# Feed-forward of a two-layer hybrid step: seven block products for a pair of up-projection tiles, down-projections over 512 features

**Profiler page.** The page is one execution under the profiler, slowest core; times in us unless marked ns, Lnnn a source line. Parts: engine busy times, 40 slices in busy tenths (PEclk is TensorE's granted clock), DMA queues, the critical chain, the costliest instruction groups (busy, mean ns, idle before and its releaser), DMA issues.

```text
span 2685.5 us, 43371 instructions
## 1 busy us (share of the span) xinstructions
PE 2512.4 (94%) x17804; PEld 2395.6 (89%) x17804; DVE 1460.8 (54%) x2239; ACT 788.0 (29%) x1415; POOL 831.8 (31%) x335
## 2 busy tenths in 40 slices
PE   7899999999998899999889999999999898999996
PEld 7779889988987899999887898899899787999996
DVE  5771465464564755255677615645645647353366
ACT  4442112344324311111144421123443343111111
POOL 3113213212433243344421232132224222333343
PEclk9999989999999999999999999999999999999998
DMA  3103212222222122222221121132232221222222
GB/s 137 42 32 98 63 42 89 76 79 93 81 67 91 48 93 81 82 82 83 83 70 43 57 82 54 42 97 81 76 100 79 67 84 56 85 79 86 78 87 98
DMA packets 66092, 204.46 MB, mean 76 GB/s; under 512 B 7984, under 2 KB 16048, under 8 KB 65920
## 3 DMA queue, kind: packets, MB, share of 16 engines
q10 hardware_dynamic: 47808, 174.08, 20.7%
q1 hardware_dynamic: 18112, 27.90, 3.2%
HBM read 190.93 MB, written 11.03 MB: 75 GB/s over the span
## 4 chain that ended last, share of the span: by engine, by line
PE 83%; DVE 10%; DVEq 3%; ACT 1%; issue 1%; DMA 1%; SPq 0%; ACTq 0%
PE job L379 65%; PE aside L442 4%; PE scores L422 3%; PE job L393 3%; PE scores L297 2%; DVE rstd L1117 2%; PE aside L432 2%; PE job L403 1%; DMA raw<-in_w 1%; DVE rstd L1125 1%; PE job L606 0%; PE job L600 0%; DVE q L1128 0%; DVE arena L1200 0%; PE aside L379 0%
## 5 line engine op out<-in xcount | busy, mean ns | idle before, releaser
L379 PE MATMUL job<-arena,w_hi 128*128 128x288 f32 (+1 forms) x9440 | 1708.0, 303 | 15.0 <-DVE q L1384 5.3
L379 PEld LDWEIGHTS job<-arena,w_hi 128*128 128x128 f32 x9440 | 1405.1, 190 | 52.8 <-issue 28.1
L722 POOL TENSOR_TENSOR w_lo<-raw,w_hi 128x1024 fp32r<-128x1024 f32 x331 | 831.6, 2512 | 1838.7 <-ACT w_hi L741 1838.7
L379 PE MATMUL job<-arena,w_lo 128*128 128x288 f32 (+1 forms) x4720 | 1023.9, 296 | 0.0
L379 PEld LDWEIGHTS job<-arena,w_lo 128*128 128x128 f32 x4720 | 768.8, 190 | 0.0
L741 ACT ACTIVATE w_hi<-raw 128x1024 fp32r<-128x1024 f32 x331 | 349.7, 1057 | 1079.9 <-PE job L379 880.0
L1091 DVE TENSOR_TENSOR tmp<-job,rstd 128x576 f32<-128x576 f32 x64 | 48.5, 757 | 226.7 <-PE job L379 226.3
L442 PEld LDWEIGHTS aside<-probT,v 128*128 128x128 f32 x992 | 130.8, 193 | 42.8 <-ACT probT L833 30.8
L442 PE MATMUL aside<-probT,v 128*128 128x128 f32 x992 | 150.5, 283 | 17.6 <-DVE arena L1200 14.7
L422 PE MATMUL scores<-k,q 128*128 128x256 f32 (+9 forms) x320 | 114.3, 443 | 37.5 <-DVE q L1308 15.2
L1600 DVE TENSOR_TENSOR m<-job,m 128x576 f32<-128x576 f32 x48 | 36.4, 758 | 199.0 <-PE job L379 199.0
(11 more groups left out here) (170 smaller groups left out, 2047.9 us busy)
## 6 DMA issues: line engine op xcount, KB each, us to landing
raw<-in_w ACTq DMA_DIRECT2D x332, 512.0 KB, 3.5
bias<-in_bias SPq DMA_DIRECT2D x16, 256.0 KB, 2.7
x<-in_x SPq DMA_DIRECT2D x4, 576.0 KB, 8.5
cs<-in_rope SPq DMA_DIRECT2D x4, 576.0 KB, 3.6
out_o_bandk<-k SPq DMA_DIRECT2D x8, 288.0 KB, 3.4
out_o_bandv<-tmp SPq DMA_DIRECT2D x8, 288.0 KB, 3.6
out_y<-x SPq DMA_DIRECT2D x4, 576.0 KB, 2.8
bias<-in_mem SPq DMA_DIRECT2D x8, 256.0 KB, 4.1
```

What stands on the lines that cost most here:

```text
L379: mm = pe.matmul(ps[0:m, po:po + nn], w[:, s, c:c + m], x[:, k, so:so + nn], start=(k == 0 and w is WHI and x is hl[0]), stop=(k == kt - 1 ...
L722: nc.gpsimd.tensor_tensor(WLO[:, u % RING, :], RAWS[:, u % RAW, :], WHI[:, u % RING, :].bitcast(F32), ALU.subtract).then_inc(lo_done, 1)
```

**Timings so far.**

| what | before |
|---|---|
| time, median of 3 (lowest to highest) | 2677.35 us (2677.04 to 2680.32) |
| the profiled execution, span from first to last instruction | 2685.5 us |
| PE busy | 2512.4 us (94%) |
| DVE busy | 1460.8 us (54%) |
| POOL busy | 831.8 us (31%) |
| ACT busy | 788.0 us (29%) |
| mean granted TensorE clock | 0.974 |
| PE on the chain that ended last | 83% |

**Reference program.**

```python
# D_MODEL = 1024, D_FF = 4096, DEPTH = 2; 512 prompt + 64 sample tokens
def trunk_layer(x, ...):
    ...                                   # mixing branches and memory attention
    u = rms_norm(x, P['g_pre_ff'][l])
    h = jnp.square(jax.nn.relu(jnp.einsum('bsd,df->bsf', u, P['w_up'][l])))
    x = x + rms_norm(jnp.einsum('bsf,fd->bsd', h, P['w_down'][l]), P['g_post_ff'][l])
    return x, new
```

**Patch.** Four of the 32 up tiles of a layer stay as they were. The other 28 go in 14 pairs. For a pair, the weights are a 2x2 array of blocks (two halves of the 1024 inputs by two output tiles), and the input a 2x2 array of blocks (the same halves by the two token halves). Seven products of sums of blocks, each of 4 x 3 = 12 matmuls of 128x288, stand in for eight block products. VectorE forms four sums of weight blocks per pair (`w_sums`) and, once a layer, four sums of input blocks, and combines the seven products, which lie in seven PSUM banks. The input sums overwrite `x`, which is stored to DRAM and loaded back. Down-projections contract 512 at a time: eight times eight jobs of 24 matmuls a layer instead of four times eight of 48. Weights are rounded and split in blocks of 512 columns, there are four raw buffers here, ScalarE rounds the hidden values instead of VectorE, and there is no loop and there are no spare units.

```diff
+FF_STEPS = [("down", 0), ("up", 0)]
+for _d in range(1, DOWNS):
+    FF_STEPS += [("up", 2 * _d - 1)] + ([("up", 2 * _d)] if 2 * _d < PAIRS else []) + [("down", _d)]
+PRODUCTS = ("b11", "t1", "t2", "b21", "b22", "t3", "t4")
...
@@ TensorE
-                chunk(first=True)
-                settle()
-                with pe.Fori(0, FF_CHUNKS - 2) as c:
-                    ...
-                    chunk()
-                chunk()
+                project_pair()
+                project(unit(), KT, U_HL, aside=True)
+                project(unit(), KT, U_HL)
+                def product(p, name):
+                    c = block(FF_FIRST["up", p] + PRODUCTS.index(name))
+                    hi, lo = X_OF[name]
+                    for k in range(4):
+                        for w, x in ((w_hi, hi), (w_hi, lo), (w_lo, hi)):
+                            mm = pe.matmul(PS[name], w[:, c + k * P:c + (k + 1) * P], x[:, k, :],
+                                           start=(k == 0 and w is w_hi and x is hi), stop=(k == 3 and w is w_lo))
+                    mm.then_inc(prod_done, 1)
+                def up(p):
+                    ...
+                    product(p, "b11")
+                    wait_combined(q - 1, "t1")
+                    product(p, "t1")
+                    product(p, "t2")
+                    ...
+                    product(p, "b21")
+                    wait_combined(q - 1, "b22")
+                    product(p, "b22")
+                    product(p, "t3")
+                    wait_combined(q - 1, "t4")
+                    product(p, "t4")
+                def down(d):
+                    ...
+                    early = [(block(b0 + e), slot()) for e in range(2)]
+                    k0 = 0
+                    for tile, count, splits in parts:
+                        pe.wait_ge(h_split, l * SPLITS + splits)
+                        for c, ps in early:
+                            job(k0, tile, count, c, ps)
+                        k0 += count
+                    ...
@@ GpSimd
+            def lo_block(l, b):
+                c = block_col(l, b)
+                pool.wait_ge(hi_done, l * PIECES + U_PLAIN + b + 1)
+                nc.gpsimd.tensor_tensor(w_lo[:, c:c + BLOCK], block_source(b), w_hi[:, c:c + BLOCK].bitcast(F32),
+                                        ALU.subtract).then_inc(lo_done, 1)
@@ ScalarE
+                def round_hidden(i, dst, src):
+                    act.wait_ge(h_squared, l * SPLITS + i + 1)
+                    act.activation(dst, src, ACT.Copy).then_inc(h_rounded, 1)
@@ VectorE
+                for e in range(3):
+                    relu(e)
+                for e in range(3):
+                    square_half(e)
+                low_hidden(0, 0, 1, TMP[:, 0:1])
+                low_hidden(1, 1, 1, TMP[:, 1:2])
+                low_hidden(2, 2, 1, SQ[:, 0:1])
+                dve.drain()
+                relu(3)
...
+                def sum_weights(p):
+                    ...
+                    v.tensor_tensor(W_SUM["t1"], b12, b11, ALU.subtract).then_inc(w_summed, 1)
+                    dve.drain()
+                    v.tensor_tensor(W_SUM["t2"], b22, W_SUM["t1"], ALU.subtract).then_inc(w_summed, 1)
+                    v.tensor_tensor(W_SUM["t3"], b22, b12, ALU.subtract).then_inc(w_summed, 1)
+                    dve.drain()
+                    v.tensor_tensor(W_SUM["t4"], b21, W_SUM["t2"], ALU.subtract).then_inc(w_summed, 1)
+                def up(p):
+                    if FF_STEPS[FF_STEPS.index(("up", p)) + 1] == ("up", p + 1):
+                        sum_weights(p + 1)
+                    ...
+                    v.tensor_tensor(U2, U1, PS["t2"], ALU.add).then_inc(combined, 1)
+                    v.tensor_tensor(TMP[:, 0, FIRST], U1, PS["b21"], ALU.add).then_inc(combined, 1)
+                    v.tensor_tensor(U4, U2, PS["t1"], ALU.add)
+                    v.tensor_tensor(TMP[:, 1, FIRST], U4, PS["b22"], ALU.add).then_inc(combined, 1)
+                    v.tensor_tensor(U3, U2, PS["t3"], ALU.add).then_inc(combined, 1)
+                    v.tensor_tensor(TMP[:, 1, SECOND], U3, PS["t1"], ALU.add).then_inc(combined, 1)
+                    ...                   # relu times rstd of tile 1
+                    v.tensor_tensor(TMP[:, 0, SECOND], U3, PS["t4"], ALU.add).then_inc(combined, 1)
+                    ...                   # relu times rstd of tile 0
+                    v.tensor_tensor(TMP, TMP, TMP, ALU.mult).then_inc(h_squared, 1)
+                    low_hidden(FF_PLAIN + p, hidden_tile(p), 2, TMP)
```

More of the change, by code:

```diff
@@ L29 @@
 FF = 4 * D
-FF_CHUNKS = FF // D
 OT = 512 // P
@@ L41, with unit_col, block_col, unit_loads @@
 U_MEM = MEM_HEADS * 3
[L42 to L45, removed]
+FF_PLAIN = 4
+PAIRS = (FF // P - FF_PLAIN) // 2
+DOWNS = FF // P // 4
+U_PLAIN = U_MLA_IN + MLA_HEADS + 3 * U_BRANCH + U_RET + U_BAND + KT + U_MEM + KT // 2 + FF_PLAIN
 RING, RAW = 4, 2
-LEAD = RING
+BLOCK = 512
+RING_BLOCKS = RING * D // BLOCK
+H_RING = 6
+FF_STEPS = [("down", 0), ("up", 0)]
+for _d in range(1, DOWNS):
+    FF_STEPS += [("up", 2 * _d - 1)] + ([("up", 2 * _d)] if 2 * _d < PAIRS else []) + [("down", _d)]
+PRODUCTS = ("b11", "t1", "t2", "b21", "b22", "t3", "t4")
+SUMS = ("t1", "t2", "t3", "t4")
+FREED = ("t2", "b21", "b22", "t3", "t1", "t4")
+FF_FIRST, FF_RAW, BLOCK_OF, LAST_OF = {}, {}, [], []
+for _step in FF_STEPS:
+    FF_FIRST[_step], FF_RAW[_step] = len(BLOCK_OF), len(LAST_OF)
+    _b, _r = len(BLOCK_OF), len(LAST_OF)
+    if _step[0] == "up":
+        BLOCK_OF += [(_n, _r + (_n in ("b12", "b22")), int(_n in ("b21", "b22")), _step[1]) for _n in PRODUCTS]
+        LAST_OF += [_b + PRODUCTS.index("b21"), _b + PRODUCTS.index("b22")]
+    else:
+        BLOCK_OF += [("raw", _r + _e // 2, _e % 2, None) for _e in range(KT)]
+        LAST_OF += [_b + 2 * _i + 1 for _i in range(KT // 2)]
+BLOCKS, FF_UNITS = len(BLOCK_OF), len(LAST_OF)
+UNITS = U_PLAIN + FF_UNITS
+PIECES = U_PLAIN + BLOCKS
+RAW_FF = 4
+SPLITS = FF_PLAIN + PAIRS
+def unit_col(l, u):
+    return (l * (2 * U_PLAIN + BLOCKS) + 2 * u) % RING_BLOCKS * BLOCK
+def block_col(l, b):
+    return (unit_col(l, U_PLAIN) + b * BLOCK) % (RING_BLOCKS * BLOCK)
+def unit_loads(l, u):
+    per_layer = U_PLAIN // RAW + -(-FF_UNITS // RAW_FF)
+    return u % RAW, (l * per_layer + u // RAW + 1) * 16
+def ff_loads(l, r):
+    slot = r % RAW_FF
+    if slot < RAW:
+        return slot, (l * (U_PLAIN // RAW + -(-FF_UNITS // RAW_FF)) + U_PLAIN // RAW + r // RAW_FF + 1) * 16
+    return slot, (l * (FF_UNITS // RAW_FF) + r // RAW_FF + 1) * 16
+assert U_PLAIN % RAW == 0 and FF_UNITS % RAW_FF == 0 and BLOCKS % 2 == 0
+def hidden_tile(p):
+    return (FF_PLAIN + 2 * p) % H_RING
 GAINS = {}
@@ L206, in build @@
         vT = tmp_sb[:, 0:KEYS]
-        RAWS = tiles(raw[:, :], RAW)
-        WHI, WLO = tiles(w_hi[:, :], RING), tiles(w_lo[:, :], RING)
+        RAWS = [raw[:, i * D:(i + 1) * D] for i in range(RAW)]
+        RAWS_FF = RAWS + [prob_all[:, i * D:(i + 1) * D] for i in range(RAW_FF - RAW)]
         ZQ = tiles(m_sb[:, 0:QR * NT], QR)
@@ L256, in build @@
         ONES = cst("ones", 0, P)
-        raw_loaded = [sem(f"raw_loaded{i}") for i in range(RAW)]
+        raw_loaded = [sem(f"raw_loaded{i}") for i in range(RAW_FF)]
         hi_done, lo_done = sem("hi_done"), sem("lo_done")
@@ new lines, in down, with job @@
+                def down(d):
+                    if d == 0:
+                        parts = [(e, 1, e + 1) for e in range(FF_PLAIN)]
+                    else:
+                        parts = [(hidden_tile(p), 2, FF_PLAIN + p + 1) for p in (2 * d - 2, 2 * d - 1)]
+                    def job(k0, tile, count, c, ps):
+                        for k in range(count):
+                            for w, x in ((w_hi, H_HL[0]), (w_hi, H_HL[1]), (w_lo, H_HL[0])):
+                                for po, nn, so in HALVES:
+                                    mm = pe.matmul(ps[:, po:po + nn], w[:, c + (k0 + k) * P:c + (k0 + k + 1) * P],
+                                                   x[:, tile + k, so:so + nn],
+                                                   start=(k0 + k == 0 and w is w_hi and x is H_HL[0]),
+                                                   stop=(k0 + k == 3 and w is w_lo))
+                        if k0 + count == 4:
+                            mm.then_inc(job_done, 1)
+                    b0 = FF_FIRST["down", d]
+                    if d:
+                        wait_combined(l * PAIRS + max(p for kind, p in FF_STEPS[:FF_STEPS.index(("down", d))]
+                                                      if kind == "up"), "b22")
+                    early = [(block(b0 + e), slot()) for e in range(2)]
[5 more added lines that the diff above has]
+                        k0 += count
+                    for e in range(2, KT):
+                        c, ps = block(b0 + e), slot()
+                        k0 = 0
+                        for tile, count, _ in parts:
```

(172 more changed lines are left out.)

262 lines of the change are left out of this document (179 added, 83 removed).

**After the run.** The edit cost 2.0% of the run time.

The changed kernel took 2730.06 us, median of four runs (2727.33 to 2735.54), beside 2678.84 us of the kernel before on the same chip: a ratio of 1.0196, 95% interval 1.0183 to 1.0209. It is about 51 us slower.

The account below looks back on a forecast made before the run. The prediction took TensorE to set the time: 336 fewer matmuls save 44.8 us, against 16 us of losses at joints and weight-block waits, a net of 29 us, giving 2648 us, range 2636 to 2674.

Parts of the forecast that it names:

- TensorE is the limit before: Feed-forward chain: TensorE sets the time without a pause, 2832 matmuls a layer in 377.85 us, 133.4 ns each.
- 336 matmuls go, 44.8 us: Fourteen pairs in two layers: each pair falls from 96 to 84 matmuls, taking 44.8 us off the path.
- The step that failed: Two pairs plus down step: VectorE has about 40 us of work in a 48 us period; no steady TensorE stall.
- The estimate of VectorE's work per pair, 14 to 16 us: Each pair: sums, combinations, relus, square and split take about 10 us on VectorE, 14 to 16 us with GpSimd's interference.
- GpSimd holding VectorE up: In the pairs: GpSimd's subtractions fill some 9 of 11.2 us and slow VectorE; a square took 2.77 instead of 0.76 us.
- The ends of the stage, 4 us and 3 us a layer: First down step waits about 4 us for the fourth plain tile, last one about 3 us for the last pair.
- 16 us were put down for all losses: Waits at the joints plus some small waits for weight blocks, together 16 us against the 44.8 us saved.
- The strongest way to a slower kernel: VectorE passes the period, weight sums come late, TensorE stalls about 2 us at 28 pairs: about 2702 us; slower 0.09.

**Why the prediction was wrong.**

The forecast was 2648 us in a range of 2636 to 2674 us, faster with a chance of 0.86. The measured 2730 us lies outside, on the other side.

The main cause of the 51 us: at each of the six middle down steps of a layer TensorE runs out of PSUM buffers. These steps of eight jobs take turns with two pairs of up tiles each. A down step has two buffers, VectorE frees the first only behind the whole tail of the pair before it (sums, two relus, square, low part, with a wait for ScalarE), and TensorE idles 2.5 to 4.3 us each time, 20.9 and 21.7 us in the two layers. With four buffers instead of two in the down steps, and the same instructions on every engine otherwise, the kernel took 2661.9 us: 68 us less, and faster than before by 0.56% (interval 0.40% to 0.73%). In the profiled executions the feed-forward stages add up: 44.8 us of matmuls saved, 82.2 us lost that four buffers give back (a wait of 2.0 us a layer in the first down step is in them too), 23.6 us lost at the stages' ends and in the first pair, in sum 61.0 us slower.

Point by point:

- That TensorE is the limit before, with 133.4 ns a matmul, and that 336 matmuls go, 44.8 us: held. The matmul count fell from 17804 to 17468, the products run at 132.6 ns, and with four buffers and GpSimd's subtraction of the low weight parts cut to an eighth the stages are 20.0 and 20.9 us shorter than before, of 22.4 us each.
- The step that failed: "two pairs are followed by a down step of 25.6 us in which VectorE has about 9 us of work, so the period of 48 us holds about 40, and the seven separate banks let TensorE run ahead. I expect no steady stall." The total held: with four buffers the two pairs and the down step take 47.9 us (from 1040.52 to 1088.40 us), and VectorE is busy 33.5 of them (182.06 us in a stretch of 260 us), not 40. What failed is reading a total as if it were an order. The seven banks let TensorE run ahead from one pair into the next, but into a down step it has, behind the pair's last-but-one product, only the last product and two jobs, 1.6 + 6.4 us. VectorE's tail behind the same product took 10.6 us (1068.92 to 1079.59 us), and with the add that frees the buffer, TensorE could go on only 11.5 us after that product (1080.40 us). 11.5 against 8.0 us: that is the wait of 3.5 us. Before the change a buffer was freed by the first instruction that VectorE ran after a job. After it, two pairs and a down step took 53.5 us in the mean of five, 5.6 us over the 47.9 us, where the same work took 51.2 us before (384 matmuls at 133.4 ns).
- The estimate of VectorE's work per pair, 14 to 16 us: roughly held. The pair with weight sums in it took 17.2 us, short waits included (1049.19 to 1066.36 us), the one without 13.1 us (1066.52 to 1079.59 us); the weight sums for the pair behind a down step stand in that step, 3.7 us.
- GpSimd holding VectorE up was seen, but counted only in VectorE's total, which had room. It stretched the tail, on which TensorE waited: a square of 128x1152 took 2.29 us, and 1.36 us with GpSimd nearly out of the way. With GpSimd subtracting only 64 of 512 columns and still two buffers, the kernel took 2680.8 us, 49 us less. So without this hold the change would have been a draw with two buffers, and a wait of 2.3 us remained at each of the six middle down steps. In the Trainium skill, the page SBUF — State Buffer, section "Who interferes with whom", says that VectorE and GpSimd share a pair of ports as an exclusive lock and that a VectorE instruction with two SBUF inputs contends with a GpSimd instruction that reads SBUF; the trace agrees, for the sums with an input in PSUM stayed at 0.45 us throughout and those with both in SBUF rose from 0.69 to 1.6 us.
- The ends of the stage, 4 us and 3 us a layer: about right in what waits, low in the price. TensorE waited 3.8 us for the fourth plain tile and 3.7 us for the last pair, and both waits stayed with four buffers. Another 2.0 us for the second eviction of the first down step (gone with four buffers) and 1.6 to 2.0 us in the first pair were not listed. With four buffers the two stages gain 21.2 us of the 44.8 us, so the ends cost 23.6 us where 16 us were put down for all losses.
- The clock was left out. At each of the waits it fell to the 1.2 GHz level, 64.9 us in the twelve down steps together, and the stage's mean clock is 0.94 after, 1.00 before. But its cost didn't simply add to that of the waits. With 26 matmuls put into each wait the clock was 0.98 and the kernel took 2725.9 us, 4.2 us less. With VectorE's four weight sums moved from behind its first add to behind its second it took 2727.6 us, 2.4 us less. With both it took 2707.5 us, 22.6 us less. At half clock the third job took 5.9 us instead of 3.2, but its successor's buffer came free only 4.2 us after its start, so at most 1.7 of the 2.7 us could be won by the clock alone.
- In the Trainium skill, the page TensorE: Matmul & The Clock Gate, section "HAM oscillation — how this bites in real kernels", prices a half-clock time at half its length. By it the rise of the clock from 0.94 to 0.98 over some 430 us, which the 26 matmuls brought, would be worth about 17 us a layer, as an estimate. Measured were 6.2 us, and the measurement decides. With the weight sums moved first, the same 26 matmuls took the clock from 0.95 to 0.98 and the stage from 430.6 to 419.3 us, 11.3 us less: the second wait had hidden a part of the gain.
- The strongest way to a slower kernel was given as VectorE needing more than the period, so that weight sums come late and TensorE stalls 2 us at each of 28 pairs. Its 2702 us was on the right side, but its mechanism is not what happened: the period had room, and no wait of TensorE between the pairs ended with a weight sum. Apart from the stages' ends and the first pair, the waits were at the 12 middle down steps.

What stays open: the price of the half clock and of the second wait each by itself, because the gains of 4.2 and 2.4 us are within the spread of the runs; and whether freeing the first buffer earlier in VectorE's program would do as well as two more buffers, which no run tried.

**What to carry to other kernels.**

When a loop gets a new kind of step, don't only compare each engine's work per period with the period. Ask of every buffer that TensorE takes at the seam which instruction frees it, behind what it stands in its engine's program, and how far ahead TensorE can run meanwhile; here one product and two jobs, 8.0 us, stood against a tail and an add of 11.5 us, and two more buffers, whose banks were free by then, were worth 68 us. Where several waits lie on top of each other at one seam, removing one shows only how far the next is behind it: two edits gave 4.2 and 2.4 us alone, hardly clear of the spread, and 22.6 us together.

**What the runs showed of the hardware.**

TensorE's clock fell at a single wait of 3.5 us, with 50 us of matmuls ahead of it without a pause (the last 44 us at full clock), and the next 6 us ran at 0.51 (25 matmuls of 128x288 in 6.0 us, 240 ns each). Filling the wait with 26 matmuls whose results nobody reads kept the joint at full clock. A shorter wait of 2.3 us, in the kernel with GpSimd's short subtraction, did not always do it: behind one of them 3.4 us ran at 0.53 with 14 matmuls, behind the one a period later 3.4 us ran at 1.00 with 24.

A VectorE instruction with both inputs in SBUF that meets a GpSimd one isn't slowed in proportion to its length. The same square of 128x1152 took either 1.36 or 2.29 us, the same sum of 128x512 either 0.69 or 1.6 us: about 0.92 us more for both. It isn't one fixed price either: the second relu of 128x576 took 1.31 us in the mean instead of 0.76, 0.55 us more, and in the kernel before a square of 128x576 that began within a GpSimd subtraction twice as wide took 2.77 us, 2.0 us more.
